# First chunk of both feed-forward nets: gate and up products interleaved by range of tokens

## The chip, the cores and the metric

The kernel runs on one core of a Trainium2 chip. The metric is device time in microseconds (us) of one execution, start to end; the runs shown are the median of three.

## The reference, cut to what matters

The program chains two transformer blocks: four layers of mixers on 512 tokens of width 1024, and then two layers that each have a mixer and a feed-forward net. Everything is float32. Only the two feed-forward nets matter here. `D_FF` is 2816.

```python
def swiglu(u, w_gate, w_up, w_down):
    return (jax.nn.silu(u @ w_gate) * (u @ w_up)) @ w_down
...
f = swiglu(modulate(rms_norm_2(h, g_pre_ffn[i]), sh_f, sc_f), w_ffn_gate[i], w_ffn_up[i], w_ffn_down[i])
h = h + gt_f * rms_norm_2(f, g_post_ffn[i])
```

In the first of the two layers the net runs on 512 "latent" tokens and 256 "context" tokens, in the second on the latent tokens alone.

## The kernel before

Tokens are taken in tiles of 128: six tiles in the first feed-forward net (tokens 0 to 767), four in the second (0 to 511). The normalised input of the net lies transposed in `feat`: features on partitions, tokens along the row.

**Each product is three matmuls.** A float32 operand is split into a rounded high part and a low remainder, and a product is high x high, high x low, low x high (L404, L405, L406 in `pe_product`). Weights are split in SBUF: ScalarE copies the high part (`act_split`, L353), VectorE subtracts to get the low part (`dve_split`, L360). Hidden values are split by VectorE alone, after the multiplication (`dve_split_row`, L498 and L500).

**The hidden width is taken in six chunks** in the order `FFN_ORDER`: first the narrow one of 256 columns (2560 to 2815), then five of 512. In a chunk, TensorE makes the gate products (hidden rows on partitions, tokens along the row), then the up products, and then the down products, which are added to `f_Y` by VectorE (L1849, L1851). ScalarE applies Silu to the gate product (L1788), VectorE multiplies by the up product (L1835) and splits the result into `HH` and `HL` (three instructions, called "a row" here). A down product waits for the hidden rows of its k-tile (`ready(k)`).

**In the first chunk the token axis is cut into ranges of 256** (`ffn_ranges`): three in the first net, two in the second; called r0, r1, r2. The chunk has two hidden tiles m0 and m1. A product of 128 hidden rows by 256 tokens is 8 k-tiles x 3 = 24 matmuls. In this chunk the gate products run range by range (`pre` is set, so `parts` is sorted by range), since the inputs of the later ranges become ready later: the net's input norm is still being made, tile by tile, and the transposes of the last two tiles (`pe_turn_next`, L640) stand between the gate products. The up products follow, hidden tile by hidden tile.

**Weights pass through a ring of four slots** (`RING`). SyncE's queue loads them in the order of the plan (`sp_weights`), each load after TensorE has finished the last product that uses the slot's former contents (the signal `("weights", c)`, put on the last product of chunk c). The gate weights of the first chunk take two slots, the up weights the other two; the down weights (two loads of 512 KB) take the gate's two slots, and the gate weights of the next chunk (two loads of 1024 KB) the up's two.

**Every engine works through a list written out in program order.** `act_take` and `dve_take` stand at fixed places in it and split the weights that are one ahead in the plan. In the first chunk VectorE's list is: subtract the low parts of the last input tiles (`dve_low`, L701); `dve_gate` (L760); a first `dve_take`, which splits the up weights; a second `dve_take`, which splits the first down weights; then all rows of the chunk; then, for each half of the down products, a `dve_take` and the copies of the products. ScalarE's list is: the affine step of the last tiles (L671); `act_take` (up weights); the Silus of the chunk, range by range; `act_gate` (a 4 KB copy on ScalarE's own DMA queue, two in the first net and one in the second, `gate_rows<-small`, L768); `act_take` (first down weights); two more.

PSUM has eight banks that are handed out in turn (`Banks.open`); a bank is opened again once its reader has signalled.

Of the kernel before, what the change touches and what calls it, by code (L numbers as in the profile page):

```python
# [11 lines left out]
P = 128  # L12
D = 1024
KT = D // P
# [157 lines left out]
def program(nc, stack, io, out):  # L172
# [3 lines left out]
    B = signal("pe_out")  # L176
    A = signal("act_out")
# [194 lines left out]
    def dve_take(dve):  # L372
        c = taken["dve"]
        taken["dve"] += 1
        for n in ([0, 1] if c == 0 else [c + 1]):
            if n < len(plan) and plan[n][6]:
                dve_split(dve, n)

    def pe_take(pe, name, k0, kt, n0, n):
        c = taken["pe"]  # L380
        taken["pe"] += 1
        assert plan[c][0] == name and plan[c][2:6] == (k0, kt, n0, n), (plan[c], name, k0, kt, n0, n)
        return c, weights_of(c)
# [102 lines left out]
    def next_row():  # L486
        r = row_at[0] % 2
        row_at[0] += 1
        return r

    def dve_split_row(dve, r, hi, lo, shape, filled, names):

        n = shape[0] * shape[1]
        v = ROWS[r][:, 0:n]
        v3 = grid(v, shape[0]) if shape[0] > 1 else v
        dve.wait_ge(*filled)
        dve.chain()
        dve.e.tensor_copy(hi, v3).then_inc(*V.put())  # L498
        dve.chain()
        dve.e.tensor_tensor(lo, v3, hi.bitcast(F32), ALU.subtract).then_inc(*V.put(*names))  # L500
# [1231 lines left out]
    def ffn_ranges(n, ranges):  # L1732

        return [(c0, 256) for c0 in range(0, sum(c for _, c in ranges), 256)] if n == 0 else ranges
# [4 lines left out]
    def ffn_next(i):  # L1739
        return ("pre", 5) if i == 0 else None  # L1740

    def pe_ffn(pe, i, tiles):
        T, E = ("ffn", i), ("endffn", i)
        Gt, HH, HL, ranges = ffn_bufs(tiles)
        hidden = lambda k, t: (HH[:, k, t * P:(t + 1) * P], HL[:, k, t * P:(t + 1) * P])
        for n, f0 in enumerate(FFN_ORDER):
            nf = min(NMAX, DFF - f0)
            some = ffn_ranges(n, ranges)
            pe_linear_feat(pe, (T, "gate", f0), "w_ffn_gate_2", f0, nf, some, pre=None if n else ("preffn", i))
            pe_linear_feat(pe, (T, "up", f0), "w_ffn_up_2", f0, nf, some)  # L1750

            def ready(k):
                pe.wait_ge(*V.of((T, "hidden", f0, k)))

            if f0 != FFN_ORDER[-1]:
                pe_linear_tok(pe, (T, "down", f0), hidden, nf // P, "w_ffn_down_2", 0, D, tiles, k0=f0 // P, ready=ready)
                B.mark((T, "downs", f0))
        two = [pe_take(pe, "w_ffn_down_2", f0 // P, nf // P, n0, NMAX) for n0 in (0, NMAX)]
        beside = turned_beside(ffn_next(i), tiles) if ffn_next(i) else [None] * len(tiles)
        for j, t in enumerate(tiles):  # L1760
            for h, (c, where) in enumerate(two):
                at = (E, h * NMAX, t)
                ps = K.open(pe, at)
                ends = [("weights", c)] if t == tiles[-1] else []
                pe_product(pe, c, ps, [(hidden(k, t), where[k]) for k in range(nf // P)], [at] + ends, ready)
            if beside[j] is not None:
                pe_turn_next(pe, ffn_next(i))
        if ffn_next(i):
            pe_turn_next(pe, ffn_next(i))
# [47 lines left out]
    def dve_ffn(dve, i, tiles):  # L1817
# [6 lines left out]
        for n, f0 in enumerate(FFN_ORDER):  # L1824
            nf = min(NMAX, DFF - f0)
            dve_take(dve)
            dve_take(dve)
            for m in range(nf // P):
                for c0, c in ffn_ranges(n, ranges):
                    at, r = ((T, "up", f0), m, c0), next_row()  # L1830
                    row = ROWS[r][:, 0:c]
                    dve.wait_ge(*B.of(at))
                    dve.wait_ge(*A.of((T, "gate", f0, m, c0)))
                    dve.chain()
                    dve.e.tensor_tensor(row, Gt[:, m, c0:c0 + c], K.at[at][:, 0:c],  # L1835
                                        ALU.mult).then_inc(*V.put(K.frees(V, at), (T, "row", f0, m, c0)))
                    dve_split_row(dve, r, HH[:, m, c0:c0 + c], HL[:, m, c0:c0 + c], (1, c), V.last(), [])
                V.mark((T, "hidden", f0, m))
            if f0 == FFN_ORDER[-1]:
                break  # L1840
            for n0 in (0, NMAX):
                dve_take(dve)
                for t in tiles:
                    at = ((T, "down", f0), n0, t)
                    y = f_Y[:, t, n0:n0 + NMAX]
                    dve.wait_ge(*B.of(at))
                    dve.chain()
                    if n == 0:
                        dve.e.tensor_copy(y, K.at[at]).then_inc(*V.put(K.frees(V, at)))  # L1849
                    else:  # L1850
                        dve.e.tensor_tensor(y, y, K.at[at], ALU.add).then_inc(*V.put(K.frees(V, at)))  # L1851
# [1596 lines left out]
```

## Time and profile before

| | |
|---|---|
| median of 3 runs | 3434.89 us (3429.46 to 3438.21) |
| profiled execution | 3432.32 us, its span 3430.5 us |
| TensorE busy (matmuls) | 3162.6 us, 92% of the span |
| VectorE, ScalarE, GpSimd busy | 49%, 35%, 9% |
| mean granted TensorE clock | 0.962 |
| first chunk of the first net | about 2104 to 2162 us of the span |
| first chunk of the second net | about 3039 to 3090 us |

The span runs from the first to the last instruction. Matmuls are pipelined, so a recorded duration is longer than the distance between two starts; stretches are read from starts. A wait stands in brackets behind the instruction that waited, with what ended it.

### The profile page before, as it was taken

The page shows a single profiled execution, that of the slowest core. Times are in us where ns is not written, and L with a number is a line of the kernel's source. Part 1 is how long each engine was busy: PE and PEld are TensorE (multiplying, and loading weights), DVE is VectorE, ACT ScalarE, POOL GpSimd, SP SyncE. Part 2 cuts the span into 40 slices and gives each one's busy share as a digit, 9 for nine tenths or more (in the row PEclk, how much of TensorE's full clock was granted, in tenths as well). Part 3 has the DMA queues.
Part 4 walks back from the last instruction along what each step waited for, and adds up shares of the span by engine and source line. Part 5 has one row for each costly group of instructions (what it writes and reads, how often), then busy time and mean ns, then how long its engine had stood idle before and what let it go on. Part 6 is the DMA issues. An engine that isn't in the chain of part 4 may idle for free.

```text
span 3430.5 us, 55268 instructions
## 1 busy us (share of the span) xinstructions
PE 3162.6 (92%) x23594; PEld 2564.4 (75%) x23594; DVE 1689.2 (49%) x2816; ACT 1211.5 (35%) x2175; POOL 295.4 (9%) x304
## 2 busy tenths in 40 slices
PE   6989989998998899899998889999999988889998
PEld 4767767755776777788886568888888765678886
DVE  3255435445433646667764554333334456644344
ACT  3315325345441455422224444111112435642222
POOL 1020010000002000144430001000000101000000
PEclk9999999999999999899997999999999989999999
DMA  5283232381324121222121002222121323032231
GB/s 207 75 325 96 95 109 75 116 293 58 102 78 178 21 97 58 75 95 95 64 73 41 25 13 44 81 74 74 50 74 50 97 58 67 1 78 94 98 106 66
DMA packets 176062, 306.57 MB, mean 89 GB/s; under 512 B 20326, under 2 KB 41639, under 8 KB 175561
## 3 DMA queue, kind: packets, MB, share of 16 engines
q1 hardware_dynamic: 148064, 278.71, 24.3%
q10 hardware_dynamic: 24041, 11.60, 1.4%
q0 software_dynamic: 3712, 12.74, 1.4%
q8 instruction: 185, 3.03, 0.4%
q14 instruction: 60, 0.49, 0.0%
HBM read 294.87 MB, written 6.80 MB: 88 GB/s over the span
## 4 chain that ended last, share of the span: by engine, by line
PE 71%; DVE 15%; ACT 9%; DMA 2%; issue 1%; POOL 1%; ACTq 0%; DVEq 0%; SPq 0%
PE psum L404 16%; PE psum L405 16%; PE psum L406 16%; PE psum L2306 5%; PE psum L920 4%; PE psum L944 3%; PE psum L929 3%; PE psum L562 2%; DVE weights_r L360 2%; ACT feat L671 2%; DVE arena L840 1%; DVE x_lat L843 1%; ACT weights_r L353 1%; PE psum L2370 1%; PE psum L2378 1%
## 5 line engine op out<-in xcount | busy, mean ns | idle before, releaser
L360 DVE TENSOR_TENSOR weights_r<-weights,weights_r 128x2048 fp32r<-128x2048 f32 (+2 forms) x170 | 368.1, 2186 | 537.4 <-ACT weights_r L353 537.1
L404 PE MATMUL psum<-feat_r,weights_r 128*128 128x512 f32 (+1 forms) x1552 | 543.2, 350 | 11.0 <-DVE feat_r L701 4.9
L404 PE MATMUL psum<-weights_r,feat_r 128*128 128x512 f32 (+2 forms) x1344 | 527.2, 392 | 24.1 <-DVE weights_r L360 15.4
L405 PE MATMUL psum<-feat_r,weights_r 128*128 128x512 f32 (+1 forms) x1552 | 541.0, 349 | 0.0
L406 PE MATMUL psum<-feat_r,weights_r 128*128 128x512 f32 (+1 forms) x1552 | 540.4, 348 | 0.0
L353 ACT ACTIVATE weights_r<-weights 128x2048 fp32r<-128x2048 f32 (+2 forms) x170 | 306.9, 1826 | 620.2 <-DMA weights<-in_w_ffn_gate 208.5
L406 PE MATMUL psum<-weights_r,feat_r 128*128 128x512 f32 (+2 forms) x1344 | 520.5, 387 | 0.0
L405 PE MATMUL psum<-weights_r,feat_r 128*128 128x512 f32 (+2 forms) x1344 | 520.0, 387 | 0.0
L404 PEld LDWEIGHTS psum<-feat_r,weights_r 128*128 128x128 f32 x1552 | 294.8, 190 | 55.8 <-DVE feat_r L701 5.2
L405 PEld LDWEIGHTS psum<-feat_r,weights_r 128*128 128x128 f32 x1552 | 294.9, 190 | 37.2
L406 PEld LDWEIGHTS psum<-feat_r,weights_r 128*128 128x128 f32 x1552 | 294.6, 190 | 37.6
L404 PEld LDWEIGHTS psum<-weights_r,feat_r 128*128 128x128 f32 x1344 | 255.7, 190 | 76.9 <-DVE weights_r L360 11.8
L406 PEld LDWEIGHTS psum<-weights_r,feat_r 128*128 128x128 f32 x1344 | 255.0, 190 | 50.5
L405 PEld LDWEIGHTS psum<-weights_r,feat_r 128*128 128x128 f32 x1344 | 255.7, 190 | 47.9
L404 PE MATMUL psum<-weights_r,arena_r 128*128 128x512 f32 x440 | 173.8, 395 | 6.4 <-DVE arena_r L500 3.5
L405 PE MATMUL psum<-weights_r,arena_r 128*128 128x512 f32 x440 | 172.5, 392 | 0.0
L406 PE MATMUL psum<-weights_r,arena_r 128*128 128x512 f32 x440 | 172.3, 392 | 0.0
L1050 DVE TENSOR_REDUCE small<-psum 128x1 f32<-128x768 f32 (+4 forms) x176 | 121.7, 691 | 36.8 <-PE psum L920 27.1
L679 POOL CAST feat_r<-feat 128x512 fp32r<-128x512 f32 x76 | 51.0, 671 | 863.4 <-ACT feat L671 863.2
L671 ACT ACTIVATE feat<-psum,small 128x128 f32<-128x128 f32 x304 | 109.5, 478 | 9.1 <-PE psum L640 9.1
L1851 DVE TENSOR_TENSOR arena<-arena,psum 128x512 f32<-128x512 f32 x80 | 55.0, 688 | 103.9 <-PE psum L406 101.5
L562 PE MATMUL psum<-weights,cond 128*32 128x512 f32 x768 | 98.8, 659 | 5.4 <-DMA weights<-in_w_mod 3.8
(470 smaller groups left out, 4545.3 us busy)
## 6 DMA issues: line engine op xcount, KB each, us to landing
weights<-in_w_mod SPq DMA_DIRECT2D x48, 2048.0 KB, 10.8
weights<-in_gla_w_in SPq DMA_DIRECT2D x24, 1024.0 KB, 5.3
weights<-in_w_ffn_gate SPq DMA_DIRECT2D x20, 1024.0 KB, 5.6
weights<-in_w_ffn_up SPq DMA_DIRECT2D x20, 1024.0 KB, 5.2
weights<-in_w_ffn_down SPq DMA_DIRECT2D x20, 1024.0 KB, 5.1
weights<-in_fox_w_in SPq DMA_DIRECT2D x16, 1024.0 KB, 5.7
weights<-in_sgu_w_in SPq DMA_DIRECT2D x12, 1024.0 KB, 5.3
weights<-in_gla_w_out SPq DMA_DIRECT2D x8, 1024.0 KB, 7.3
```

Of the source, the lines that this page charges most:

```text
L353: act.e.activation(WEI_r[:, s * SLOT + HALF:s * SLOT + HALF + n], WEI_t[:, s * SLOT:s * SLOT + n], ACT.Copy).then_inc(*A.put(("weights", c ...
L360: dve.e.tensor_tensor(WEI_r[:, s * SLOT:s * SLOT + n], WEI_t[:, s * SLOT:s * SLOT + n], WEI_r[:, s * SLOT + HALF:s * SLOT + HALF + n].bitc ...
L404: pe.e.matmul(ps, lh, rh, start=first, stop=False)
L405: pe.e.matmul(ps, lh, rl, start=False, stop=False)
L406: done = pe.e.matmul(ps, ll, rh, start=False, stop=last)
L562: done = pe.e.matmul(ps[32 * j:32 * j + 32, :], cond_at(mod, k, b), where[k][0], start=b == 0 and k < 4, stop=b == 1 and k >= 4)
L671: act.e.activation(FL_plain[:, k, t * P:(t + 1) * P], K.at[at][:, m * P:(m + 1) * P], ACT.Identity, bias=PRE_B[:, c0 + k:c0 + k + 1], scal ...
L920: done = pe.e.matmul(ps[m][:, n0:n0 + w], lt, rh, start=first, stop=last)
L929: done = pe.e.transpose(ps[:, j * P:(j + 1) * P], PR[n % 3][:, j * P:(j + 1) * P], ident)
L944: done = pe.e.matmul(ps[half, 0:P], units[m]["values"][j], PTR[m % 2][:, j * P:(j + 1) * P], start=j == 0, stop=j == last)
L1050: dve.e.tensor_reduce(NEGM[:, i:i + 1], src, AX.X, ALU.max, negate=True).then_inc(*V.put((tag, "max", n)))
L2306: done = pe.e.matmul(out_[rows, (h - heads[0]) * 64:(h - heads[0] + 1) * 64], lhsT[rows, h, :], rhs[rows] if len(rhs.shape) == 2 else rhs[ ...
```

## The change

In the first chunk of both nets TensorE now makes, for each range in turn, the gate products of that range and then its up products: gate r0, up r0, gate r1, up r1 (and gate r2, up r2 in the first net). Both weights are taken at the start and released with the last range's products: the gate weights after the last range's gate products, the up weights after its up products. VectorE goes through its rows range by range, and its second `dve_take` (first down weights) now stands ahead of the last range's rows instead of ahead of all rows. The mark that says a hidden tile is ready is put after the last range's row of that tile. ScalarE's list and the other five chunks stay as they were.

```diff
+    def pe_ffn_first(pe, i, f0, nf, some):
+
+        both = [(part, *pe_take(pe, name, 0, KT, f0, nf)) for part, name in (("gate", "w_ffn_gate_2"), ("up", "w_ffn_up_2"))]
+        pre = ("preffn", i)
+        for c0, cw in some:
+            for part, c, where in both:
+                for m0 in range(0, nf, P):
+                    m = min(P, nf - m0)
+                    if part == "gate":
+                        pe_feat_ready(pe, pre, range(c0 // P, (c0 + cw) // P))
+                    at = ((("ffn", i), part, f0), m0 // P, c0)
+                    ps = K.open(pe, at)
+                    ends = [("weights", c)] if (c0, m0) == (some[-1][0], (nf - 1) // P * P) else []
+                    terms = [((where[k][0][:, m0:m0 + m], where[k][1][:, m0:m0 + m]), feat_cols(k, c0, cw))
+                             for k in range(KT)]
+                    pe_product(pe, c, ps[0:m, 0:cw], terms, [at] + ends)
+                    if part == "gate":
+                        pe_turn_next(pe, pre)
+
     def pe_ffn(pe, i, tiles):
...
-            some = ffn_ranges(n, ranges)
-            pe_linear_feat(pe, (T, "gate", f0), "w_ffn_gate_2", f0, nf, some, pre=None if n else ("preffn", i))
-            pe_linear_feat(pe, (T, "up", f0), "w_ffn_up_2", f0, nf, some)
+            if n == 0:
+                pe_ffn_first(pe, i, f0, nf, ffn_ranges(0, ranges))
+            else:
+                pe_linear_feat(pe, (T, "gate", f0), "w_ffn_gate_2", f0, nf, ranges)
+                pe_linear_feat(pe, (T, "up", f0), "w_ffn_up_2", f0, nf, ranges)
...
             dve_take(dve)
-            dve_take(dve)
-            for m in range(nf // P):
-                for c0, c in ffn_ranges(n, ranges):
...
-                V.mark((T, "hidden", f0, m))
+            parts = [(m, c0, c) for m in range(nf // P) for c0, c in ffn_ranges(n, ranges)]
+            if n == 0:
+                parts.sort(key=lambda part: part[1])
+            else:
+                dve_take(dve)
+            for m, c0, c in parts:
+                if n == 0 and (m, c0) == (0, parts[-1][1]):
+                    dve_take(dve)
...
+                if (m, c0) in [part[0:2] for part in parts if part[1] == parts[-1][1]]:
+                    V.mark((T, "hidden", f0, m))
```

## Rows read from the trace of the kernel before

**Rows 1.** The page: busy time of each engine; chain that ended last, by engine.

```profile
PE 3162.6 (92%) x23594; PEld 2564.4 (75%) x23594; DVE 1689.2 (49%) x2816; ACT 1211.5 (35%) x2175; POOL 295.4 (9%) x304
...
PE 71%; DVE 15%; ACT 9%; DMA 2%; issue 1%; POOL 1%; ACTq 0%; DVEq 0%; SPq 0%
```

**Rows 2.** TensorE's timeline, first net: start, length, instruction, [idle before <- what ended it].

```profile
2113.17 0.36 PE L404 MATMUL psum<-feat_r,weights_r 128*128 128x256 f32 x1
...
2120.55 0.35 PE L404 MATMUL psum<-feat_r,weights_r 128*128 128x256 f32 x1 [1.40 <-ACT arena L1788]
...
2143.66 0.40 PE L404 MATMUL psum<-weights_r,arena_r 128*128 128x512 f32 x1
...
2145.62 0.50 PE L404 MATMUL psum<-weights_r,arena_r 128*128 128x512 f32 x1 [1.10 <-DVE arena_r L500]
```

**Rows 3.** VectorE's timeline, first net: last low part, splits of up and down weights, first row.

```profile
2117.53 0.69 DVE L701 TENSOR_TENSOR feat_r<-feat,feat_r 128x512 fp32r<-128x512 f32 x1 [0.71 <-POOL feat_r L679]
...
2118.69 2.35 DVE L360 TENSOR_TENSOR weights_r<-weights,weights_r 128x1024 fp32r<-128x1024 f32 x2
2136.36 1.23 DVE L360 TENSOR_TENSOR weights_r<-weights,weights_r 128x1024 fp32r<-128x1024 f32 x1 [15.32 <-ACT weights_r L353]
2137.69 0.42 DVE L1835 TENSOR_TENSOR rows<-arena,psum 128x256 f32<-128x256 f32 x1
```

**Rows 4.** ScalarE's and its DMA queue's timeline, first net, and then second net.

```profile
2126.64 1.05 ACTq L768 DMA_DIRECT2D gate_rows<-small  x2
2135.27 1.06 ACT L353 ACTIVATE weights_r<-weights 128x1024 fp32r<-128x1024 f32 x1 [8.31 <-DMA weights<-in_w_ffn_down]
...
3069.08 1.06 ACT L353 ACTIVATE weights_r<-weights 128x1024 fp32r<-128x1024 f32 x1 [6.77 <-DMA weights<-in_w_ffn_down]
```

**Rows 5.** SyncE's DMA queue, first net, and then second net.

```profile
2126.57 0.88 SPq L345 DMA_DIRECT2D weights<-in_w_ffn_down  x2
...
3061.91 0.88 SPq L345 DMA_DIRECT2D weights<-in_w_ffn_down  x2
3073.43 0.92 SPq L345 DMA_DIRECT2D weights<-in_w_ffn_gate  x2
```

**Rows 6.** TensorE's timeline, second net.

```profile
3053.47 0.55 PE L404 MATMUL psum<-feat_r,weights_r 128*128 128x256 f32 x1 [4.95 <-DVE feat_r L701]
...
3058.94 0.32 PE L405 MATMUL psum<-feat_r,weights_r 128*128 128x256 f32 x1
...
3074.17 0.47 PE L404 MATMUL psum<-weights_r,arena_r 128*128 128x512 f32 x1 [0.77 <-DVE arena_r L500]
...
3076.70 0.80 PE L404 MATMUL psum<-weights_r,arena_r 128*128 128x512 f32 x1 [1.60 <-DVE arena_r L500]
...
3082.84 0.43 PE L406 MATMUL psum<-weights_r,arena_r 128*128 128x512 f32 x1
...
3089.92 0.39 PE L404 MATMUL psum<-feat_r,weights_r 128*128 128x512 f32 x1
```

**Rows 7.** VectorE's timeline, second net: up weights' split, first row, next gate weights' split.

```profile
3053.53 2.35 DVE L360 TENSOR_TENSOR weights_r<-weights,weights_r 128x1024 fp32r<-128x1024 f32 x2
...
3071.50 0.42 DVE L1835 TENSOR_TENSOR rows<-arena,psum 128x256 f32<-128x256 f32 x1
...
3085.29 4.49 DVE L360 TENSOR_TENSOR weights_r<-weights,weights_r 128x2048 fp32r<-128x2048 f32 x2
```

**Rows 8.** Stretches: us, PE busy (instructions), granted clock, DMA share, GB/s.

```profile
2162.00:2300.00 138.00, 138.00 (x747) 1.00 0.20 65
...
3078.00:3082.00 4.00, 4.00 (x11) 0.50 1.05 405
```

**Rows 9.** DMA issues: KB each, median us from issue to landing.

```profile
weights<-in_w_ffn_up SPq DMA_DIRECT2D x4, 512.0 KB, 3.9
weights<-in_w_ffn_down SPq DMA_DIRECT2D x4, 512.0 KB, 8.7
...
gate_rows<-small ACTq DMA_DIRECT2D x10, 4.0 KB, 12.7
```

More of the change, by code:

```diff
@@ L1826, in dve_ffn @@
             dve_take(dve)
-            dve_take(dve)
-            for m in range(nf // P):
-                for c0, c in ffn_ranges(n, ranges):
[L1830 to L1837, printed above, removed]
-                V.mark((T, "hidden", f0, m))
+            parts = [(m, c0, c) for m in range(nf // P) for c0, c in ffn_ranges(n, ranges)]
[6 more added lines that the diff above has]
+                    dve_take(dve)
+                at, r = ((T, "up", f0), m, c0), next_row()
+                row = ROWS[r][:, 0:c]
+                dve.wait_ge(*B.of(at))
+                dve.wait_ge(*A.of((T, "gate", f0, m, c0)))
+                dve.chain()
+                dve.e.tensor_tensor(row, Gt[:, m, c0:c0 + c], K.at[at][:, 0:c],
+                                    ALU.mult).then_inc(*V.put(K.frees(V, at), (T, "row", f0, m, c0)))
+                dve_split_row(dve, r, HH[:, m, c0:c0 + c], HL[:, m, c0:c0 + c], (1, c), V.last(), [])
+                if (m, c0) in [part[0:2] for part in parts if part[1] == parts[-1][1]]:
+                    V.mark((T, "hidden", f0, m))
             if f0 == FFN_ORDER[-1]:
```

## The prediction, made blind

> **What bounds the kernel now.** I read the page first. TensorE is busy for 92% of the span and holds 71% of the chain that ended last [rows 1]: whatever delays TensorE's stream delays the end. So I went to TensorE's timeline around the first chunk of each net, and then to the queues of the engines that feed it.
>
> In the first net [rows 2], TensorE starts gate r1 at 2113.17, waits 1.40 us for a PSUM bank, starts gate r2 at 2120.55 and then runs eight products without a gap (two gate, six up) to 2143.66: 23.11 / 8 = 2.89 us for one. The down products start at 2143.66 and wait 1.10 us for the second hidden tile, until 2145.62.
>
> In the second net [rows 6] it waits 4.95 us for the last tiles' low parts, starts gate r1 at 3053.47, and after the up products waits 0.77 and 1.60 us for hidden rows (3074.17, 3076.70). After each of these holes matmuls run slowly: 25 start between 3053.47 and 3058.94, which at 2.89 us for 24 would be 3.0 us instead of 5.47; and 14 start between 3076.70 and 3082.84, at a granted clock of 0.50 [rows 8], the 1.2 GHz level, so that half of these 6.14 us is lost.
>
> Later there is no cover for a delay: from 2162 to 2300 TensorE is busy for 138.00 of 138.00 us at clock 1.00 [rows 8], and what it will consume there is loaded and split as it releases slots. I therefore carry a delay of the first down products to the end, one for one.
>
> **The change, part by part.** The work is the same: twelve products in the first net, eight in the second, as many rows, Silus, splits and loads. Only order and release points change.
>
> *Where up r0 can start.* The intent is plain: up r0 fills the time in which gate r1 and r2 wait for their inputs. But up r0 needs the up weights' low parts, and VectorE makes these in its first take, which stands behind the last input tile's low part in its list: L701 at 2117.53, the split of the up weights from 2118.69, 2.35 us for two halves [rows 3]. ScalarE's half of the split, ahead of it, stands behind the last affine steps in its list. The change moves neither. The first half is done at 2118.69 + 1.18 = 2119.87; TensorE can start at some 2120.1 (0.2 us is my allowance for the hand-over). Gate r1, which ran from 2113.17 on, now stands behind that. So TensorE is idle from 2113.17 to 2120.1, and ten products are left instead of eight: 2120.1 + 10 x 2.89 = 2149.0.
>
> *The clock.* That hole of 6.9 us is longer than the 4.95 us after which the second net's gate r1 lost 5.47 - 3.0 = 2.5 us [rows 6]; bounds are 0 (the holes of 1.40 and 1.10 us in [rows 2] cost nothing: the eight products after the first ran at 2.89 us) and 3.1 (half of 6.14). I take 2.5: the products end at 2151.5 instead of 2143.66, **7.8 us later**.
>
> *The down weights.* Their slots are those of the gate weights, now released with the last range's gate products, only two products before the end. Before, the loads were issued at 2126.57 [rows 5], just behind gate r2, whose two products from 2120.55 on end at 2126.33, and six up products (17.3 us) covered what follows. Now the release is at 2151.5 - 5.78 + 0.24 = 2145.96. What follows is serial: load (8.7 us until ScalarE starts at 2135.27 [rows 4]), ScalarE's copy 1.06, VectorE's subtraction 1.23, first row at 2137.69 [rows 3]: 11.12 us from issue to first row. The loads are slow there, 8.7 us against 3.9 for the up weights of equal size [rows 9], with the `gate_rows` copies issued beside them at 2126.64 [rows 4], which take 12.7 us for 4 KB. `act_gate` still follows the last Silu, so the two stay together. I keep the 11.12 (bound below: 3.9 instead of 8.7, 6.3).
>
> The Trainium skill (DMA: Bandwidth & Descriptors, "Anatomy of one DMA") fits a DMA's time, on GpSimd's path, as about 2.0 us plus its bytes at 436 GB/s: an estimate of 3.2 us for 512 KB. The 8.7 us of the row disagree, so the measurement stands; by the figure of the Trainium skill's page the sum below would be some 9 us less, over both nets.
>
> VectorE waits in its second take for that split, ahead of the last range's rows. Queued behind it are these two rows, then the split of the other down half and the copies; TensorE waits for the rows. Six rows and the hand-over took 2145.62 - 2137.69 = 7.93 us [rows 2, 3], 1.32 each; two are left. First row of r2: 2145.96 + 11.12 = 2157.1; hidden m0 at 2158.4, m1 at 2159.7; the matmul that stood at 2145.62 starts at 2159.8: **14.2 us later**. TensorE is idle from 2151.5 to 2158.4, so the clock falls again. In the second net the same down products lost 6.14 / 2 = 3.1 us [rows 6, 8]; I take 3.0, bounds 0 and 3.1. First net: 14.2 + 3.0 = **17.2 us**.
>
> *Second net.* VectorE splits the up weights from 3053.53 [rows 7]; up r0 starts at 3053.53 + 1.18 + 0.2 = 3054.9, against gate r1 at 3053.47: 1.4 us later. In both orders six products are left there, and both starts meet the low clock, so the products end 1.4 us later. The gate release, just behind gate r1 before (3061.91 [rows 5]), is now behind four products instead of two: 3061.91 + 1.4 + 5.8 = 3069.1. From issue to first row took 3071.50 - 3061.91 = 9.59 us [rows 5, 7] (bound below 6.4, with 3.9 for its load of 7.2, which ScalarE awaited until 3069.08 [rows 4]). First row of r1: 3078.7, the second hidden tile at 3081.3 and its matmul at 3081.4 instead of 3076.70: **4.7 us**. The clock is low there before and after.
>
> *At nothing:* Silus and rows of r0 and r1 (they run while TensorE makes products for 17 us and more); PSUM banks (gate r1 needs the bank of gate r0, read long before); the `gate_rows` transfers that GpSimd queues (19 us later, first needed at the net's end); SyncE's queue, which waits at the down loads longer and then issues the next gate weights 7.8 and 1.4 us later than before, with TensorE later by 17 and 5.
>
> **Sum:** 17.2 + 4.7 = 21.9 us. 3432.3 + 21.9 = 3454.2 for the profiled execution; it lies 2.6 us under the median, so I forecast 3434.9 + 21.9 = 3456.8, rounded to **3456 us**.
>
> **Rivals.**
>
> *The down weights come at an unhindered load's speed* (3.9 instead of 8.7 and 7.2). If the `gate_rows` copies did no harm, the chains shrink by 4.8 and 3.2 us, TensorE's hole in the first net to some 2.1 us, and the clock may hold: 14.2 - 4.8 + (4.7 - 3.2) = 10.9, and 13.9 with the clock loss: 3446 to 3449. Against it: both nets show the slow loads, and the neighbours keep their places. Chance 0.12; at the lower of the two times it borders on no measurable change, so 0.02 of it goes there. The 3.2 us of the Trainium skill's page would take another 1.4 off.
>
> *Not slower: the down products do not wait at all.* If the chain from release to the second-last row (before 11.1 + 1.3 us) fitted into the two up products behind the release, 5.5 us, only the start of up r0 would count: first net 7.8 - 1.1 (the wait in [rows 2] goes), second 1.4 - 2.4 (both waits in [rows 6]) - 3.0 (the clock stays up). That is +2.7, 3438 us, no measurable change. The bound of 6.3 us plus a row of 1.3 speaks against it. Chance 0.05 for all that ends within the measurement's bound.
>
> *The next gate weights come late as well.* In the second net their second half was split by 3085.29 + 4.49 = 3089.78 [rows 7], needed about 2.7 us into the products that start at 3089.92 [rows 6]. They are queued at 3073.43 [rows 5] behind the down loads. If they slip with these, by 7.2 us, they are ready at 3097.0 and needed at 3097.3; a few us more are a stall, in either net. Up to 6 us on top: 3462. Chance 0.15.
>
> *Faster: the interleaving does what it is for.* It would need the up weights split before the last input tiles; then up r0 fills the 4.95 us and spares 2.5 of clock in the second net. VectorE's list excludes it [rows 3, 7]. Chance 0.03, at some 3425.
>
> **How the numbers follow.** My case, 0.65, gives 3456; its own range, from the clock terms' bounds, is 3451 to 3459. The range 3445 to 3463 takes in the fast loads below and the late gate weights above, and leaves the last two rivals out. A change of under 0.3% (10.3 us) can't be told from none in this kernel's runs. Slower by more: 0.65 + 0.15 + 0.10 = 0.90; same 0.05 + 0.02 = 0.07; faster 0.03.
>
> **What would show it.** In the new profile: a hole on TensorE from about 2113 to 2120, ended by VectorE's weight split (L360); the down loads issued within 6 us of the end of the products; a second hole of 6 to 7 us before the first down product, ended by L500, with ScalarE waiting for the down load; granted clock 0.5 after both. The prediction is wrong if VectorE's split of the up weights stands earlier than the last low part, or if the down loads land in under 5 us.

## The result, and the profile after

The changed kernel takes 3443.01 us (median of nine runs, 3438.32 to 3459.19), against 3429.57 us (nine runs, 3422.97 to 3438.21) for the kernel before. The ratio is 1.0048, with a 95% interval from 1.0029 to 1.0066: slower by about 16.5 us (0.0048 x 3429.57), between 10 and 23. (The ratio is taken over all the runs; the quotient of the two medians alone is 1.0039.) The forecast was a ratio of 3456 / 3434.89 = 1.0061. The plain 3443.01 us lies under the forecast range of 3445 to 3463, but the kernel before, too, was 5.3 us faster in these runs than in the three that the forecast started from; measured from that start, the ratio gives 3434.89 x 1.0048 = 3451.4 us (3444.9 to 3457.6).

TensorE's timeline of the changed kernel answers to [rows 2] and [rows 6]: start, length, instruction, idle time before it and what ended it.

```profile
2114.64 0.58 PE L404 MATMUL psum<-feat_r,weights_r 128*128 128x256 f32 x1 [6.54 <-DVE weights_r L360]
...
2144.83 0.28 PE L406 MATMUL psum<-feat_r,weights_r 128*128 128x256 f32 x1
2152.59 0.77 PE L404 MATMUL psum<-weights_r,arena_r 128*128 128x512 f32 x1 [7.48 <-DVE arena_r L500]
...
2154.01 0.63 PE L404 MATMUL psum<-weights_r,arena_r 128*128 128x512 f32 x1
...
2155.59 0.40 PE L405 MATMUL psum<-weights_r,arena_r 128*128 128x512 f32 x1
...
3058.94 0.58 PE L404 MATMUL psum<-feat_r,weights_r 128*128 128x256 f32 x1 [6.29 <-DVE weights_r L360]
...
3087.46 0.77 PE L404 MATMUL psum<-weights_r,arena_r 128*128 128x512 f32 x1 [9.05 <-DVE arena_r L500]
...
3088.88 0.73 PE L404 MATMUL psum<-weights_r,arena_r 128*128 128x512 f32 x1
```

There are two holes in each net. The first, ended by VectorE's split of the up weights (L360), is where up r0 stands in TensorE's list. The second, ended by the split of hidden rows (L500), stands before the first down product. Where a hole is given "from start to start" below, it counts from the start of the last matmul before it, which is 0.3 to 0.4 us more than the idle time in brackets.

VectorE's timeline shows what ends the first hole, and the end of the second one (this answers to [rows 3] and [rows 7]; the row is L1861 in the changed file):

```profile
2112.21 0.69 DVE L701 TENSOR_TENSOR feat_r<-feat,feat_r 128x512 fp32r<-128x512 f32 x1 [0.70 <-POOL feat_r L679]
...
2113.36 2.35 DVE L360 TENSOR_TENSOR weights_r<-weights,weights_r 128x1024 fp32r<-128x1024 f32 x2
...
2149.90 1.23 DVE L360 TENSOR_TENSOR weights_r<-weights,weights_r 128x1024 fp32r<-128x1024 f32 x1 [15.06 <-ACT weights_r L353]
2151.23 0.42 DVE L1861 TENSOR_TENSOR rows<-arena,psum 128x256 f32<-128x256 f32 x1
...
3086.10 0.42 DVE L1861 TENSOR_TENSOR rows<-arena,psum 128x256 f32<-128x256 f32 x1
```

The second hole follows backwards: row, VectorE's subtraction, ScalarE's copy, and the load on SyncE's queue that ScalarE waited for. ScalarE and its own DMA queue (ACTq), and then SyncE's queue, answer to [rows 4] and [rows 5]:

```profile
2139.45 1.05 ACTq L768 DMA_DIRECT2D gate_rows<-small  x2
2148.82 1.06 ACT L353 ACTIVATE weights_r<-weights 128x1024 fp32r<-128x1024 f32 x1 [9.04 <-DMA weights<-in_w_ffn_down]
...
3072.75 0.41 ACTq L768 DMA_DIRECT2D gate_rows<-small  x1
3083.69 1.06 ACT L353 ACTIVATE weights_r<-weights 128x1024 fp32r<-128x1024 f32 x1 [10.62 <-DMA weights<-in_w_ffn_down]
```

```profile
2139.38 0.88 SPq L345 DMA_DIRECT2D weights<-in_w_ffn_down  x2
...
3072.68 1.00 SPq L345 DMA_DIRECT2D weights<-in_w_ffn_down  x2
```

The small copies leave 0.07 us behind the down loads, and ScalarE starts 9.44 us (2148.82 - 2139.38) and 11.01 us after the issue; before it was 8.70 and 7.17 [rows 4, 5]. I call this time the **landing** of a down load.

The granted clock after the holes, in windows: us, TensorE busy (instructions), granted clock, DMA share, GB/s.

```profile
2114.60:2118.00 3.40, 3.36 (x16) 0.52 0.02 5
2118.00:2121.00 3.00, 3.00 (x27) 1.00 0.00 0
...
2152.60:2155.00 2.40, 2.40 (x6) 0.50 0.70 123
2155.00:2158.00 3.00, 3.00 (x14) 0.93 0.85 199
```

**The measure used below** is the *stretch* of a net's first chunk: from the start of its first gate product to the start of the next chunk's first gate product. Before: 2104.15 to 2161.43 and 3039.26 to 3089.92, so 57.28 and 50.66 us. Changed: 2098.86 to 2170.34 and 3043.41 to 3100.04, so 71.48 and 56.63 us. The change cost 14.20 + 5.97 = 20.17 us in these two executions. Their spans differ by 10.0 us only (3440.5 - 3430.5), since code that no edit touches scatters: the first stretch starts anywhere from 2096.7 to 2109.0, and between the two stretches lie some 872.5 or some 877.5 us, in both TensorE orders. A stretch is seen in one execution, a ratio in many. I therefore read mechanisms from stretches and gains from ratios.

### The profile page after: what moved, and what is told of

Same layout as the page of the kernel before. It is cut to its first block, busy times and chain, and to the rows that moved or that the text cites. A ratio compares the mean times of both kernels' runs of the same rounds, so it can differ in the third digit from the quotient of the medians.

```text
span 3440.5 us, 55266 instructions
## 1 busy us (share of the span) xinstructions
PE 3154.2 (92%) x23594; PEld 2559.7 (74%) x23594; DVE 1688.9 (49%) x2816; ACT 1210.1 (35%) x2175; POOL 295.5 (9%) x304
## 4 chain that ended last, share of the span: by engine, by line
PE 73%; DVE 15%; ACT 8%; DMA 2%; issue 1%; POOL 1%; ACTq 0%; DVEq 0%; SPq 0%
PE psum L404 17%; PE psum L405 16%; PE psum L406 16%; PE psum L2333 4%; PE psum L920 4%; PE psum L944 3%; PE psum L929 3%; PE psum L562 2%; DVE weights_r L360 2%; ACT feat L671 2%; DVE arena L840 1%; DVE x_lat L843 1%; PE psum L2397 1%; PE psum L2405 1%; PE psum L2325 1%
## 5 line engine op out<-in xcount | busy, mean ns | idle before, releaser
L360 DVE TENSOR_TENSOR weights_r<-weights,weights_r 128x2048 fp32r<-128x2048 f32 (+2 forms) x170 | 368.4, 2188 | 545.7 <-ACT weights_r L353 545.6
L404 PE MATMUL psum<-weights_r,arena_r 128*128 128x512 f32 x440 | 173.9, 395 | 19.4 <-DVE arena_r L500 16.5
L404 PEld LDWEIGHTS psum<-weights_r,arena_r 128*128 128x128 f32 x440 | 83.3, 189 | 40.0 <-DVE arena_r L500 11.7
L1809 ACT ACTIVATE arena<-psum 128x512 f32<-128x512 f32 (+1 forms) x70 | 35.5, 507 | 213.5 <-PE psum L406 212.2
```

Source lines behind the costliest of these rows:

```text
L360: dve.e.tensor_tensor(WEI_r[:, s * SLOT:s * SLOT + n], WEI_t[:, s * SLOT:s * SLOT + n], WEI_r[:, s * SLOT + HALF:s * SLOT + HALF + n].bitc ...
L404: pe.e.matmul(ps, lh, rh, start=first, stop=False)
```

## The experiments

The first four each take away one suspected cost; the others combine repairs or put them into the old TensorE order, and E11 has no edit. All are edits of the changed kernel unless the old order is named.

| kernel | first net, us | second net, us | ratio to before (95%) |
|---|---|---|---|
| before | 57.28 | 50.66 | 1 |
| changed | 71.48 | 56.63 | 1.0048 (1.0029 to 1.0066) |
| changed, again (E11) | 68.55 | 53.11 | 1.0048 (1.0034 to 1.0063) |
| E1 up split early | 64.83 | 44.17 | 1.0014 (1.0004 to 1.0025) |
| E2 small copies ahead of Silus | 67.19 | 50.51 | 1.0041 (1.0026 to 1.0056) |
| E3 rows before the down split | 68.63 | 51.05 | 1.0049 (1.0032 to 1.0066) |
| E4 gates released earlier | 63.38 | 45.91 | 1.0011 (1.0001 to 1.0020) |
| E5 = E1 + E2 + E3 | 64.39 | 45.25 | 1.0009 (0.9998 to 1.0020) |
| E6 = E5, gate r2 before up r1 | 64.24 | 45.39 | 1.0016 (1.0004 to 1.0027) |
| E7 old order, E2 + E3 | 61.11 | 46.71 | 1.0005 (0.9993 to 1.0017) |
| E8 old order, E1 | 56.73 | 48.36 | 1.0002 (0.9991 to 1.0013) |
| E9 E1, copies between Silus | 60.17 | 46.42 | 1.0005 (0.9995 to 1.0015) |
| E10 E9, E6's order, split between rows | 56.66 | 45.65 | 1.0001 (0.9991 to 1.0012) |
| E12 E10, copies a chunk later | 56.66 | 40.45 | 0.9972 (0.9961 to 0.9983) |

### E1: the up weights are split ahead of the last input tiles

```diff
     # act_end; dve_end has the same with dve_take and dve_low
+        if pre[0] == "preffn":
+            act_take(act)
         for t in tiles[-2:]:
...
     # act_ffn; dve_ffn has the same with dve_take
-            act_take(act)
+            if n:
+                act_take(act)
```

> The changed kernel, with the split of the up weights (both engines) moved ahead of the last two input tiles. Lengths are read from the first gate product of the first chunk to the first gate product of the next chunk: 57.3 us (first net) and 50.7 us (second net) in the kernel before, 71.5 and 56.6 in the changed one. My theory: up r0 starts late because this split stands behind the last low part in VectorE's list. Then up r0 follows the last transpose within 1 us, the clock stays up, and the lengths fall to about 63 and 49 us; the wait before the down products stays at 7 to 9 us. Rival: something else holds up r0 back (its load, a PSUM bank); then the lengths stay at 71 and 57, or grow by the 2 us by which the last input tiles come later.

Measured: the stretches fall by 6.65 and 12.46 us against the changed kernel's first profile (by 3.7 and 8.9 against its repeat, E11), and the ratio to 1.0014 (1.0004 to 1.0025). A part of the second net's fall is the landing, 5.4 us here against 11.0, which this edit does not touch. VectorE's timeline of E1 shows the new order, the split ahead of the low parts:

```profile
2117.06 2.36 DVE L360 TENSOR_TENSOR weights_r<-weights,weights_r 128x1024 fp32r<-128x1024 f32 x2
...
2120.08 0.69 DVE L701 TENSOR_TENSOR feat_r<-feat,feat_r 128x512 fp32r<-128x512 f32 x1 [0.65 <-POOL feat_r L679]
```

The first hole is gone, so its cause is settled: the interleaving had been given to TensorE's list alone, while VectorE's list still made the low parts first. The second hole stays (7.42 us from start to start before the first down product in the first net, 3.71 in the second), and the kernel is still not faster than before. The late start of up r0 is one part of the loss; the late release of the gate slots is the other (E4).

### E2: the small copies go ahead of the Silus

```diff
     # act_ffn, first chunk
+                for v in range(2 - i):
+                    act_gate(act, E, v)
             for m, c0, c in parts:
...
-            if n == 0:
-                for v in range(2 - i):
-                    act_gate(act, E, v)
```

> The changed kernel, with the 4 KB copies of the gate columns issued ahead of the chunk's Silus instead of behind them, so that they no longer run beside the down loads. My theory: they make the down loads slow. Then the first down load takes 4 to 5 us instead of 9, the wait before the down products shrinks by 4 to 5 us in the first net and by 3 or more in the second, and the lengths fall from 71.5 and 56.6 to 64 to 67 and 50 to 54 us (the lower end if the clock then stays up). Rival: the down loads are slow by their own shape or because two are queued at once; then the lengths stay within 1 us.

Measured on ScalarE's timeline of E2:

```profile
2118.01 1.00 ACTq L768 DMA_DIRECT2D gate_rows<-small  x2
...
2148.42 1.06 ACT L353 ACTIVATE weights_r<-weights 128x1024 fp32r<-128x1024 f32 x1 [3.65 <-DMA weights<-in_w_ffn_down]
...
3081.33 1.06 ACT L353 ACTIVATE weights_r<-weights 128x1024 fp32r<-128x1024 f32 x1 [3.62 <-DMA weights<-in_w_ffn_down]
```

The down loads were issued at 2144.38 and 3077.31, so their landings are 4.04 and 4.02 us instead of 9.44 and 11.01. No row, split or product of the down weights was touched: the copies of 4 KB beside them are what made these 512 KB loads slow (in the changed kernel's first net GpSimd's broadcasts, which wait for the copies, were issued only at 2151.54, when the first load had landed). The hole before the down products shrinks to 2.37 and 2.35 us from start to start, against 7.76 and 9.33. The stretches are 10.4 us below the changed kernel's and 4.0 below its repeat (E11), but the first hole (6.5 and 6.3 us) is untouched, and the ratio of 1.0041 has an interval that overlaps the changed kernel's: the copies are a part of the loss, and the smaller one.

### E3: the last range's rows stand before the split of the down weights

```diff
     # dve_ffn, first chunk
-                if n == 0 and (m, c0) == (0, parts[-1][1]):
-                    dve_take(dve)
...
+            if n == 0:
+                dve_take(dve)
```

> The changed kernel, with VectorE's split of the first down weights moved behind the rows of the last range. My theory: the chain of load, copy, split and two rows is serial, and the two rows are its tail. Then TensorE starts the down products 1.3 us earlier, without the wait for the second hidden tile, and each length falls by 2.6 us, to 69 and 54. Rival: the load alone counts; then the lengths stay within 0.7 us.

Measured: 68.63 and 51.05 us, which is 2.9 and 5.6 less than in the changed kernel's first profile, but against its repeat (E11) 0.1 more and 2.1 less; the ratio is 1.0049. TensorE's timeline of E3 in the first net:

```profile
2152.71 0.47 PE L404 MATMUL psum<-weights_r,arena_r 128*128 128x512 f32 x1 [3.10 <-DVE weights_r L360]
```

With the rows first, TensorE waits for the split itself (L360): 3.39 and 3.06 us from start to start. The order on VectorE only decides which of the two comes last. Most of what both nets gained is the landing, 6.4 and 6.1 us here against 9.4 and 11.0, which this edit does not touch: a scatter that only the repeat put in its place.

### E4: the gate products end earlier in TensorE's list

```diff
     # pe_ffn_first: first net gate r0, up r0, gate r1, gate r2, up r1, up r2;
     # second net gate r0, gate r1, up r0, up r1
-        for c0, cw in some:
-            for part, c, where in both:
+        gate, up = both
+        order = [(gate, some[0]), (up, some[0])] if len(some) > 2 else []
+        rest = some[1:] if order else some
+        order += [(gate, one) for one in rest] + [(up, one) for one in rest]
+        for (part, c, where), (c0, cw) in order:
+            if True:
```

> The changed kernel, with TensorE's order gate r0, up r0, gate r1, gate r2, up r1, up r2 in the first net, and gate r0, gate r1, up r0, up r1 in the second, VectorE's list as in the changed kernel. My theory: the late release of the gate weights costs what of the down load's chain is not covered. Two products more (5.8 us) then stand behind the release: first net 71.5 - 5.8 - 0 to 3 (clock) = 63 to 66 us; second net 56.6 - 5.8 - 1.4 to the level of the kernel before less two rows, 47 to 50 us. Rival: the release does not matter, since the load is slow in any case and ends when the gate copies end; then the first net stays at 70 to 72.

Measured, on VectorE's and then TensorE's timeline of E4 in the first net:

```profile
2146.43 0.42 DVE L1865 TENSOR_TENSOR rows<-arena,psum 128x256 f32<-128x256 f32 x1 [0.54 <-PE psum L406]
...
2150.57 0.50 PE L404 MATMUL psum<-weights_r,arena_r 128*128 128x512 f32 x1 [0.61 <-DVE arena_r L500]
```

The down loads are issued 12.8 us before the second line (2137.78). The wait left among the first down products is 0.61 us in both nets (0.99 and 1.00 from start to start), and no low clock follows it. The stretches are 63.38 and 45.91 us and the ratio is 1.0011 (1.0001 to 1.0020). Two up products more behind the release cover the whole chain from load to row, at the 5.2 us that the landing took here: VectorE, done with the split, waits 0.54 us for the up product before the first row of r2. The changed kernel's 9.4 us would by the same steps (copy, split, rows) have left some 1.5 us uncovered, an estimate. The first net keeps its first hole here, so its 8.1 us less (5.2 against the repeat) are the release's and the landing's together; the second net is back in the old TensorE order, with that order's wait for the low parts (4.93 us) in place of the first hole, and its second hole is gone. That the release matters beyond the landing's scatter rests on the ratio, from 1.0048 to 1.0011 over ten runs.

### E5 and E6: the repairs together

```diff
     # E5: the edits of E1, E2 and E3. E6 also, in pe_ffn_first:
+        order = [(each, one) for one in some for each in both]
+        if len(some) == 3:
+            order[3], order[4] = order[4], order[3]
...
```

> The changed kernel with all three repairs: the up weights split ahead of the last input tiles, the gate copies issued ahead of the Silus, the last rows ahead of the first down split. My theory: the three losses are separate and each repair takes its own away, so up r0 starts at once, the down load takes 4 us, and the wait before the down products falls to about 1 us. First net 56 to 58 us (57.3 in the kernel before), second net 40 to 42 (50.7): 9 to 12 us faster than the kernel before. Rival: the interleaving itself has no gain (TensorE's products fill the same time in any order), and the repairs only bring back the times of before: 57 and 50, no difference.

> As the kernel with all three repairs, and in the first net gate r2 ahead of up r1, so that the gate weights are released two products earlier. My theory: the remaining wait before the first net's down products, about 1 us, goes; first net 55.5 to 57, second net as with the three repairs, 40 to 42. Rival: nothing is left to gain there, since the last rows end behind the products in any case: equal within 0.5 us.

Measured: 64.39 and 45.25 us for E5, 64.24 and 45.39 for E6; ratios 1.0009 and 1.0016. **The theory that the repairs add up fell**: E5's first net is only 0.44 us better than E1's, and E6's earlier release adds nothing. Both miss their expected 56 to 58 (55.5 to 57) and 40 to 42 us. TensorE's timeline of E5 shows a new wait, for ScalarE's Silu (L1816), and one for the split of the down weights, now behind the rows:

```profile
2119.95 0.52 PE L404 MATMUL psum<-feat_r,weights_r 128*128 128x256 f32 x1 [3.73 <-ACT arena L1816]
...
2147.27 0.68 PE L404 MATMUL psum<-weights_r,arena_r 128*128 128x512 f32 x1 [2.53 <-DVE weights_r L360]
```

ScalarE's timeline of E5 tells why the Silu was late:

```profile
2117.19 1.00 ACTq L768 DMA_DIRECT2D gate_rows<-small  x2
2118.22 1.28 ACT L1816 ACT_TABLE_LOAD   x1 [2.79 <-DVE small L760]
2119.52 0.80 ACT L1816 ACTIVATE arena<-psum 128x256 f32<-128x256 f32 x2
```

The copies need `small`, which VectorE makes in `dve_gate` (L760), behind the last low parts; everything after them on ScalarE stood still for 2.79 us. The Silus free the PSUM banks, so gate r1 on TensorE waited 3.73 us for a bank. Two repairs that were each right got into each other's way through a list in program order.

### E7 and E8: the repairs in the old TensorE order

```diff
     # E7: kernel before, with E2's edit and the first split of down weights behind the rows
-            dve_take(dve)
+            if n:
+                dve_take(dve)
...
+            if n == 0:
+                dve_take(dve)
     # E8: kernel before, with E1's edit
```

> The kernel before, TensorE's order untouched, with two of the three repairs: the gate copies ahead of the Silus and VectorE's first down split behind the rows. My theory: the waits at the first down products are the rows', held up by that split; without it the rows follow the up products one by one. First net 56 to 57 us instead of 57.3; in the second net the waits of 0.8 and 1.6 us shrink to about 1.3 and the clock stays up, 45.5 to 47.5 instead of 50.7. Some 5 us faster than before, half of the gain of the interleaved kernel with its repairs. Rival: the gain of that kernel is the repairs' alone; then this one reaches 40 to 42 in the second net too.

> The kernel before with only the up weights' split moved ahead of the last two input tiles. My theory: the early split pays only where up r0 waits for it; in the old order it holds the last inputs back by 2.1 us. First net 57.3 to 59.5, second net 52 to 53 us; not faster. Rival: the split is on the critical path in both orders; then both lengths fall by 2 us.

Measured: E7 61.11 and 46.71 us, ratio 1.0005 (0.9993 to 1.0017); E8 56.73 and 48.36 us, ratio 1.0002 (0.9991 to 1.0013). Neither is faster than before. E7's first net is 4 us longer than I expected: the Silus are late as in E5 (TensorE waits 2.29 us at gate r2 instead of 1.40), TensorE waits 2.53 us for the split of the down weights, now behind the rows, and the landings were 7.0 and 6.5 us although the copies had been issued 7 us and more before. In E8 the low parts are later, as my theory had it; TensorE's timeline of E8 at gate r1 in the second net:

```profile
3052.56 0.55 PE L404 MATMUL psum<-feat_r,weights_r 128*128 128x256 f32 x1 [6.83 <-DVE feat_r L701]
```

That is 6.83 us instead of 4.95 [rows 6]. It was regained behind it, since the down loads landed in 5.0 and 6.1 us and the waits before the down products were 1.0 and 1.9 us. I had expected E8 to be longer than the kernel before, and its stretches are 2.8 us shorter: a miss.

### E9 and E10: the copies between two Silus

```diff
     # E9: E1's edit, and in act_ffn (act_gate behind the Silus goes)
             for m, c0, c in parts:
+                if n == 0 and (m, c0) == (0, 256):
+                    for v in range(2 - i):
+                        act_gate(act, E, v)
     # E10: E9, E6's order, and in dve_ffn
-                if n == 0 and (m, c0) == (0, parts[-1][1]):
+                if n == 0 and (m, c0) == (1, parts[-1][1]):
                     dve_take(dve)
```

> The changed kernel with two repairs, the early split of the up weights and the gate copies away from the down loads, the copies now between ScalarE's Silus of r0 and r1, so that gate r1's banks come free in time. VectorE's first down split stays ahead of the last rows. My theory: the three repairs together lost because the copies held the Silus back (a hole of 4.0 us at gate r1) and the split behind the rows became the tail (2.8 us). Then the hole at gate r1 is back at 1.2 us, the down load takes 4 us, the wait before the down products is 2.4 us as with the copies early alone; first net 58.5 to 61, second net 41.5 to 44. Rival: the holes come from elsewhere; 64 and 45 again.

> As the one with two repairs apart, with gate r2 ahead of up r1 in the first net, and VectorE's first down split between the two rows of the last range. My theory: what then stands between the last product and the down products is one row in the first net (about 1 us) and the split and one row in the second (about 2 us, in two waits); the clock stays up in the first net. First net 55.5 to 57.5, second net 40.5 to 43: 8 to 11 us under the kernel before. Rival: the lengths come out so, but the whole time does not move beyond its scatter, since the rest of the program varies by as much.

Measured: E9 60.17 and 46.42 us, ratio 1.0005 (0.9995 to 1.0015); E10 56.66 and 45.65 us, ratio 1.0001 (0.9991 to 1.0012). The hole at gate r1 is 1.23 us in E9's first net instead of 4.0 (from start to start), so E5's reading holds. The second net missed its expectation, with 6.04 us before the down products. ScalarE's timeline of E9:

```profile
3051.60 0.37 ACTq L768 DMA_DIRECT2D gate_rows<-small  x1
...
3065.38 1.06 ACT L353 ACTIVATE weights_r<-weights 128x1024 fp32r<-128x1024 f32 x1 [7.32 <-DMA weights<-in_w_ffn_down]
```

and GpSimd's, which waits for that copy before it issues a broadcast of its rows:

```profile
3062.53 0.54 POOL L776 DMA_DIRECT2D cond<-gate_rows  x1 [12.04 <-DMA gate_rows<-small]
```

The down load was issued at 3057.67, 6 us behind the copy, while the copy was still under way until about 3062; it took 7.71 us. So an issue some microseconds ahead of the load doesn't get the copy out of its way. Whether the copy or GpSimd's broadcasts behind it held the load can't be told apart here, but E10's first net shows that the broadcasts alone can. GpSimd's, SyncE's and ScalarE's timelines of E10 there, one line each:

```profile
2128.96 1.06 POOL L776 DMA_DIRECT2D arena<-gate_rows  x2 [1.42 <-DMA gate_rows<-small]
...
2129.27 0.91 SPq L345 DMA_DIRECT2D weights<-in_w_ffn_down  x2
...
2136.93 1.06 ACT L353 ACTIVATE weights_r<-weights 128x1024 fp32r<-128x1024 f32 x1 [7.27 <-DMA weights<-in_w_ffn_down]
```

In E10 both copies had landed by 2128.96, when GpSimd issued the last two of its four broadcasts of 256 KB; the load issued at 2129.27 took 7.66 us beside them. In E9's first net, where the copies had landed 6 us before the load, it took 3.93 us.

E10's waits before the down products are shorter than E9's: 0.61 us against 1.98 and 0.30 in the first net, 4.21 against 5.76 in the second. Its second net missed the expected 40.5 to 43 us all the same. Its stretches are 5.6 us shorter than before, with no gain in time; I have no cause for that beyond the scatter of single executions.

### E11: the changed kernel once more

No edit; the question is how far one execution's stretches may be trusted.

> The changed kernel itself, unaltered, for a second look at how far its two stretches and the rest repeat. My theory: both stretches repeat within 3 us (71.5 and 56.6; only the down load's landing moves), and the stretches outside them, which the change does not touch, move by 5 us from one execution to the next. Rival: the rest of the program became faster with the change by some 5 us each before and between the nets, which would repeat (first gate product of the first net at 2099, 873 us between the stretches).

Measured: 68.55 and 53.11 us, ratio 1.0048 (1.0034 to 1.0063). ScalarE's timeline in the first net, for down loads issued at 2140.38:

```profile
2146.34 1.06 ACT L353 ACTIVATE weights_r<-weights 128x1024 fp32r<-128x1024 f32 x1 [5.56 <-DMA weights<-in_w_ffn_down]
```

The landings are 6.0 and 6.0 us instead of 9.4 and 11.0, and the holes before the down products 4.28 and 4.33 us instead of 7.76 and 9.33 from start to start; the clock took back a little of that (1.7 us lost behind the first net's first hole instead of 1.4). So a stretch scatters by some 3 us from one execution to the next, mostly with the landing. Between its two stretches lie 872.1 us, as in the changed kernel's first profile (873.1), but E7 and E8 in the old order have this too, and E9 and E10 in the new one have some 877.5: the change is not its cause.

### E12: the copies a chunk later

```diff
     # E10, but act_gate stands behind the second chunk's takes
+            if n == 1:
+                for v in range(2 - i):
+                    act_gate(act, E, v)
```

> As the best guess, with the gate copies moved one chunk later, behind the second chunk's splits, so that neither they nor the transfers that GpSimd issues behind them run beside the first chunk's down loads. In the best guess, with the copies between the Silus, the down load still took 7.7 us in the second net. My theory: it is again the copies' traffic, now its second part; then the load takes 4 us in both nets, the hole before the second net's down products falls from 4.5 to about 1 us, first net 56 to 57.5, second net 41 to 43 us, 8 to 10 us under the kernel before in sum, and the time falls by 0.1 to 0.3%. Rival: the load scatters for reasons outside the chunk; then 45 us again.

Measured: 56.66 and 40.45 us; 3418.74 us against 3429.55, ratio 0.9972 (0.9961 to 0.9983). This beats both kernels. ScalarE's timeline of E12 in the second net, for a down load issued at 3053.67:

```profile
3057.68 1.06 ACT L353 ACTIVATE weights_r<-weights 128x1024 fp32r<-128x1024 f32 x1 [3.62 <-DMA weights<-in_w_ffn_down]
```

and TensorE's timeline in the second net:

```profile
3047.64 0.36 PE L404 MATMUL psum<-feat_r,weights_r 128*128 128x256 f32 x1 [1.04 <-DVE small L760]
...
3060.05 0.50 PE L404 MATMUL psum<-weights_r,arena_r 128*128 128x512 f32 x1 [0.66 <-DVE weights_r L360]
...
3061.37 0.50 PE L404 MATMUL psum<-weights_r,arena_r 128*128 128x512 f32 x1 [0.35 <-DVE arena_r L500]
```

The landing is 3.97 us in the first net and 4.01 in the second. Behind the transposes, before which TensorE waits 1.34 us here and 1.35 in the kernel before, the longest wait of the second net is 1.04 us, and the clock holds. The windows over the second net's chunk, of the kernel before and then of E12 (columns as above):

```profile
3039.00:3090.00 51.00, 42.08 (x257) 0.87 0.50 114
```

```profile
3031.00:3072.00 41.00, 37.27 (x258) 1.00 0.39 129
```

TensorE's work is the same. 9 us of holes became 4, and the clock went from 0.87 to 1.00. Against E10 only the copies moved, and with them the broadcasts that wait for them. The first net's stretch is E10's, since the four products behind the release there cover even a landing of 7.7 us; the second net's is 5.2 us shorter. The ratios of E10 and E12 lie some 10 us apart, and what made the rest of that is not shown. What was not tried is the old order with the copies a chunk later; E12 therefore does not show what the interleaving by itself is worth, and the ratios of E8 in the old order (1.0002) and of E9 and E10 in the new one (1.0005, 1.0001) show no difference.

## Why the prediction was right, and where its terms were off

**The start of up r0** went as the prediction had it: a hole of 6.54 us ended by L360. Relative to the start of the stretch, up r0 starts at 15.78 us (2114.64 - 2098.86), against 15.95 in the prediction (2120.1 - 2104.15). E1 takes the split forward and the hole goes.

**The clock** is the term that was mis-sized. Behind the first hole, ten products took 30.3 us (2114.64 to 2144.95) instead of 28.9: 1.4 us lost, not 2.5, and the products end 6.6 us later instead of 7.8. Behind the second hole I took 3.0 us on top, and 0.5 came: seven matmuls ran at about half clock from 2152.59 to 2155.59, but the three of the first hidden tile ran while the second tile's row was still being made, and cost nothing. Both lie within the bounds given (0 to 3.1). Together 1.9 instead of 5.5 us.

**The serial chain of the down weights** is confirmed in kind and, in the first net, in size: from issue to first row 11.85 us (2139.38 to 2151.23) against 11.12, and the second hidden tile's matmul 13.7 us later against 14.2. First net: 13.7 + 0.5 = 14.2 us, forecast 17.2. E4 shows that the late release causes it, E2 that the small copies lengthen it. That the size fits is in part luck: the landing was 9.4 us in this execution, and in the repeat 6.0, with 8.4 us from issue to first row.

**The second net** lost more than forecast, since the landing rose to 11.0 us where I had kept 7.2: from issue to first row 13.4 us against 9.59. The second hidden tile's matmul came 8.0 us later, forecast 4.7, and 2.1 were given back behind it (3088.88 to 3100.04 is 11.2 us; 3076.70 to 3089.92 was 13.2 [rows 6]), as the low clock ended sooner. Net 6.0 us, forecast 4.7.

**The sum** was 21.9 us; the two profiled executions show 20.2, the repeat 68.55 + 53.11 - 107.94 = 13.7, the timed runs 16.5 (10 to 23). That the sum came so near the first profile's 20.2 is luck in part: the clock was put 3.6 us too high in the first net, and the second net's landing 3.8 us too low. The prediction had fixed the landing in each net at the one value that the trace of before shows. It scatters: with the copies issued beside it, 5.0 to 11.0 us in the fourteen landings of the kernel before, the changed one, its repeat, E1, E3, E4 and E8. The repeat's 6.0 lie between my case and the first rival.

**The rivals.** An unhindered load is what E2 and E12 show once the copies are moved: 4.0 us. The fit of the Trainium skill (DMA: Bandwidth & Descriptors, "Anatomy of one DMA") is for GpSimd's path; worked out for 512 KB it is an estimate of 3.2 us. These loads are on SyncE's queue, and the shortest landing in a run here is 3.9 us, until ScalarE's copy starts. The copies' effect on the load is measured alone, by E2. The down products did wait, so "the chain is covered" fell for the change as it stands, and holds for E4 with two products more and a landing of 5.2 us. Late next gate weights did not show: no such wait stands in either net. "Faster" needed VectorE's list changed as well, which E1 confirmed; alone it did not suffice.

**What stays open:** how much of the landing's length is the copies' and how much the broadcasts'; why E10 is no faster than before while its stretches are 5.6 us shorter (the stretches of the kernel before were seen in one execution only); what sets the landing between 5 and 11 us with the same neighbours; what each net alone contributes to the ratio, which was not run.

## What to carry to other kernels

When one engine's order is changed, write down for each moved step who makes its operands and where that stands in *their* lists: here TensorE asked for the up weights some 6.5 us before VectorE's list had made them. A reordering also moves release points; count how much work is left behind the release and compare it with the whole chain that the release starts (here two products, 5.6 us, against a chain of 8 to 13 us). Before rewriting an order that waits on a load, look for a small slow transfer issued beside the load: moving the copies of 4 KB and the broadcasts behind them, with the lists repaired, is what brought a gain.

## What the runs showed of the hardware that was not expected

A copy of 4 KB on ScalarE's queue takes 9.3 to 10.2 us from issue to landing where no down load runs beside it (E2, E5, and the first nets of E6, E9 and E10) and 11.6 to 15.4 us where one is issued with it. It makes the loads land in 5.0 to 11.0 us instead of 4.0, with a wide scatter for one and the same kernel (9.4 and 11.0, then 6.0 and 6.0). A load issued 6 us behind the copy was still slow (7.7 us, E9), and so was one issued behind the landed copies, beside GpSimd's four broadcasts of 256 KB (7.7 us, E10).

The granted clock fell to 0.50 to 0.52, the 1.2 GHz level, behind the changed kernel's two holes in the first net, and was 1.00 again from 2118 and 0.93 from 2155 on. In the kernel before, it stood at 0.50 behind the second net's two short holes of 0.77 and 1.60 us, while holes of 1.40 and 1.10 us in the first net cost nothing [rows 2, 6, 8], nor did the 0.61 us of E4. Holes of almost one length went either way: in E7, 2.53 us before the first net's down products and 2.44 us before the second net's, each ended by the split (L360). The windows behind them (columns as above):

```profile
2150.20:2154.00 3.80, 3.72 (x10) 0.57 1.05 405
3076.60:3080.00 3.40, 3.35 (x15) 1.00 1.05 408
```

Untouched code between the two stretches takes either some 872.5 or some 877.5 us from one execution to the next, which is about a third of what the change did.
